# Splitting the softplus sums of a stick-breaking attention in two f32r products, and merging the semaphores of small loads

## The diff under test

In the attention stage the f32 product of the triangle with softplus becomes two f32r products, with the upper part of softplus and with the rest. ScalarE makes the upper part (`high`, a copy), GpSimd the rest (`low`, a subtraction), both one step ahead of `sums`; `sums` waits for `low`. The sums of the later blocks stay f32. In the convolution stage one semaphore serves the conv weights and the two small sample loads, which are issued after the first tile load instead of the third; GpSimd and VectorE begin when all three have landed; the sample part comes one tile earlier. In the gates stage TensorE waits for all three loads instead of the first. In the retention the sample values wait for the sample gates as well, a load that is issued seven loads later.

```diff
--- before.py
+++ after.py
@@ -711,15 +711,18 @@
         suf, om = sb("page_suffix", [128, 2, W]), sb("page_masked", [128, 512])
         s_gate, s_gated = sb("sample_gate", [128, 4, S]), sb("sample_gated", [128, 4, S])
         vtok = sb("vtok", [128, 2, T // 128, 128])
-        ident_r, mask_r = (sb(n, [128, 128], f32r) for n in ("ident_r", "mask_r"))
+        ident_r, mask_r, tri_r = (sb(n, [128, 128], f32r) for n in ("ident_r", "mask_r", "neg_tri_r"))
         zc = sb("zc", [128, 3, 512])
         sp_ = sb("softplus", [128, 3, 512])
+        sp_hi = sb("softplus_hi", [128, 3, 512], f32r)
+        sp_lo = sb("softplus_lo", [128, 3, 512], f32r)
         acc = sb("later_blocks", [128, 4, 512])
         zeros = sb("zeros", [128, 128])
         a = sb("a", [128, 4, 512])
         raw_in, kh_done, qh_done, prepared = ([sem(f"{n}{u}") for u in range(2)] for n in ("raw_in", "kh", "qh", "prep"))
         v_in, gate_in, tables_done, vt_done, vtok_done = (sem(x) for x in ("v_in", "gate_in", "tables", "vt_done", "vtok"))
-        z_done, zc_done, e_done, l_done, sp_done = (sem(x) for x in ("z", "zc", "e", "l", "sp"))
+        z_done, zc_done, e_done, l_done, sp_done, hi_done, lo_done = (
+            sem(x) for x in ("z", "zc", "e", "l", "sp", "sp_hi", "sp_lo"))
         acc_done, sum_done, a_done, av_done, og_done, stored, zeroed = (
             sem(x) for x in ("acc", "sum", "a", "av", "og", "stored", "zeroed"))
         kp_in, vp_in = ([sem(f"{n}{u}") for u in range(2)] for n in ("k_pages_in", "v_pages_in"))
@@ -808,8 +811,9 @@
             def sums(t):
                 n0 = n0_of(t)
                 o = ps[:, ZB + t % NZ, n0:512]
-                pe.wait_ge(sp_done, t + 1)
-                last = pe.matmul(o, k.c("neg_tri"), sp_[:, t % 3, n0:512], start=False, stop=top(t), skip_group_check=True)
+                pe.wait_ge(lo_done, t + 1)
+                pe.matmul(o, tri_r[:, :], sp_hi[:, t % 3, n0:512], start=False, stop=False, skip_group_check=True)
+                last = pe.matmul(o, tri_r[:, :], sp_lo[:, t % 3, n0:512], start=False, stop=top(t), skip_group_check=True)
                 if not top(t):
                     n1 = n0_of(t - 2)
                     pe.wait_ge(acc_done, accs(t - 1))
...
@@ -909,7 +913,7 @@
                 dve.wait_ge(l_done, t + 1)
                 if t >= 3:
                     dve.wait_ge(acc_done, accs(t - 2))
-                    dve.wait_ge(sum_done, t - 2)
+                    dve.wait_ge(lo_done, t - 2)
                 dve.scalar_tensor_tensor(sp_[:, t % 3, n0:512], ps[:, ZB + t % NZ, n0:512], bias(t),
                                          zc[:, t % 3, n0:512], ALU.add, ALU.max).then_inc(sp_done, 1)
 
@@ -1036,6 +1040,13 @@
                 act.wait_ge(e_done, t + 1)
                 act.activation(zt, zt, AF.Ln, bias=k.c("ones")[:, 0:1]).then_inc(l_done, 1)
 
+            def high(t):
+                n0 = n0_of(t)
+                act.wait_ge(sp_done, t + 1)
+                if t >= 3:
+                    act.wait_ge(sum_done, t - 2)
+                act.copy(sp_hi[:, t % 3, n0:512], sp_[:, t % 3, n0:512]).then_inc(hi_done, 1)
+
             def weight(t):
                 n0 = n0_of(t)
                 act.wait_ge(sum_done, t + 1)
@@ -1059,19 +1070,22 @@
 
             act.preload_act_table_set("natural_log_exp_and_others")
             prepare(0, 0)
-            for dst, src in ((ident_r, k.c("ident")), (mask_r, k.sb_mask[:, :])):
+            for dst, src in ((ident_r, k.c("ident")), (mask_r, k.sb_mask[:, :]), (tri_r, k.c("neg_tri"))):
                 act.copy(dst[:, :], src).then_inc(tables_done, 1)
             prepare(0, 1)
             for half in range(2):
                 values(0, half, OB + 1 - half)
             for t in range(3):
                 logarithm(t)
+            high(0)
             for p in range(PAIRS):
                 last_pair, values_too, scores_too = p == PAIRS - 1, p + NW < S, p + NW + 1 < S
                 for s in range(NS):
                     t = NS * p + s
                     if t >= 1:
                         weight(t - 1)
+                    if t + 1 < NT_:
+                        high(t + 1)
                     if t + 3 < NT_:
                         logarithm(t + 3)
                     if s == 0 and p and values_too:
@@ -1105,9 +1119,18 @@
                     last_op = pool.tensor_tensor(new[:, n1:512], old[:, n1:512], x[:, n1:512], ALU.add)
                 last_op.then_inc(acc_done, 1)
 
+            def low(t):
+                n0 = n0_of(t)
+                pool.wait_ge(hi_done, t + 1)
+                pool.tensor_tensor(sp_lo[:, t % 3, n0:512], sp_[:, t % 3, n0:512], sp_hi[:, t % 3, n0:512].bitcast(f32),
+                                   ALU.subtract).then_inc(lo_done, 1)
+
+            low(0)
             for t in range(NT_):
                 if not last_block(t):
                     later(t)
+                if t + 1 < NT_:
+                    low(t + 1)
 
 
 HEAD_MEM, HEAD_Q = 32, 4
...
@@ -1732,12 +1755,12 @@
 
         @block.sync
         def _(sp):
-            sp.dma_start(w[:, :, :], conv_w).then_inc(w_in, 16)
+            sp.dma_start(w[:, :, :], conv_w).then_inc(small_in, 16)
             for n, g in enumerate(order):
                 a = AB_QKV + GROUP * g
                 sp.dma_start(x[:, GROUP * g:GROUP * g + GROUP, TAPS - 1:TAPS - 1 + T],
                              ab[a:a + GROUP, :, 0:T].rearrange("t p n -> p t n")).then_inc(x_in[g], 16)
-                if n == 2:
+                if n == 0:
                     sp.dma_start(new[:, :, :], ab[AB_QKV:AB_QKV + N, :, T:NT].rearrange("t p n -> p t n")).then_inc(small_in, 16)
                     sp.dma_start(buf[:, :, :, :], conv_buf.rearrange("t p s j -> p t s j")).then_inc(small_in, 16)
             sp.wait_ge(tail_done, 1)
@@ -1756,7 +1779,7 @@
         @block.gpsimd
         def _(pool):
             pool.memset(x[:, :, 0:TAPS - 1], 0.0).then_inc(zeroed, 1)
-            pool.wait_ge(w_in, 16)
+            pool.wait_ge(small_in, 48)
             for i in range(GH):
                 for j in range(TAPS):
                     last = pool.tensor_tensor(diag[:, i, j, :], k.c("ident"),
@@ -1790,11 +1813,10 @@
         @block.vector
         def _(dve):
             dve.wait_ge(zeroed, 1)
-            dve.wait_ge(w_in, 16)
+            dve.wait_ge(small_in, 48)
 
             def samples():
 
-                dve.wait_ge(small_in, 32)
                 for j in range(TAPS):
                     src = buf[:, :, :, j] if j < TAPS - 1 else new[:, :, :]
                     ws = w[:, :, j:j + 1].broadcast_to((128, N, S))
@@ -1818,7 +1840,7 @@
                     dve.wait_ge(chain, (TAPS - 1) * t + j)
                     dve.scalar_tensor_tensor(a, x[:, t, j:j + T], w[:, t, j:j + 1], a, ALU.mult,
                                              ALU.add).then_inc(chain if j < TAPS - 1 else conv_done, 1)
-                if t == 1:
+                if t == 0:
                     samples()
             for t in range(NQK):
                 dve.wait_ge(r_done, t + 1)
@@ -1829,20 +1851,15 @@
 
         @block.scalar
         def _(act):
-            def square(t):
-                act.wait_ge(silu_done, t + 1)
-                act.activation(x[:, t, 0:NT], y[:, t, :], AF.Square).then_inc(sq_done, 1)
-
             for t in range(NQK):
                 act.wait_ge(conv_done, t + 1)
                 act.activation(y[:, t, 0:T], acc[:, t % 2, :], AF.Silu).then_inc(silu_done, 1)
-                if t == 1:
+                if t == 0:
                     act.wait_ge(chain_s, 2 * TAPS - 1)
                     act.activation(y[:, :, T:NT], acc_s[:, :, :], AF.Silu).then_inc(silu_s_done, 1)
                     act.wait_ge(silu_s_done, 1)
-                    square(0)
-                if t:
-                    square(t)
+                act.wait_ge(silu_done, t + 1)
+                act.activation(x[:, t, 0:NT], y[:, t, :], AF.Square).then_inc(sq_done, 1)
                 if t % 2:
                     i = t // 2
                     act.wait_ge(pe_conv_done, i + 1)
...
@@ -1915,7 +1932,7 @@
 
         @block.sync
         def _(sp):
-            sp.dma_start(raw[:, :], ab[AB_GATES][0:8, :]).then_inc(gates_in, 16)
+            sp.dma_start(raw[:, :], ab[AB_GATES][0:8, :]).then_inc(loaded, 16)
             sp.dma_start(al[:, :], a_log.broadcast_to((128, GH))).then_inc(loaded, 16)
             sp.dma_start(db[:, :], dt_bias.broadcast_to((128, GH))).then_inc(loaded, 16)
 
@@ -1925,7 +1942,7 @@
 
         @block.tensor
         def _(pe):
-            pe.wait_ge(gates_in, 16)
+            pe.wait_ge(loaded, 48)
             for t in range(NTT):
                 n = min(128, NT - 128 * t)
                 last = pe.transpose(ps[0:n, 0, 8 * t:8 * t + 8], raw[:, 128 * t:128 * t + n], k.c("ident")[0:8, 0:8])
@@ -1952,7 +1969,6 @@
             dve.tensor_copy(gt[:, 0:NCK, :], ps[:, 0, 0:8 * NCK].rearrange("p (t h) -> p t h", h=8)).then_inc(gt_done, 1)
```

(23 more changed lines are left out.)

## The program it belongs to

```python
def stick_breaking_block(q, k, v, bias, q_pos, k_pos):
    z = (jnp.einsum('bqhd,bkhd->bhqk', q, k).astype(jnp.float32) * (SB_HEAD_DIM ** -0.5)
         + bias.astype(jnp.float32)[None, :, None, None])
    mask = k_pos[None, :] < q_pos[:, None]
    log_keep = jnp.where(mask, jax.nn.log_sigmoid(-z), 0.0)
    between = lax.cumsum(log_keep, axis=3, reverse=True) - log_keep
    a = jnp.where(mask, jnp.exp(jax.nn.log_sigmoid(z) + between), 0.0)
    return jnp.einsum('bhqk,bkhd->bqhd', a.astype(v.dtype), v)

def causal_conv(x_new, buf, w):
    xx = jnp.concatenate([buf.astype(x_new.dtype), x_new], axis=1)
    y = lax.conv_general_dilated(xx, w[:, None, :].astype(xx.dtype), window_strides=(1,), padding='VALID',
                                 dimension_numbers=('NWC', 'WIO', 'NWC'), feature_group_count=xx.shape[-1])
    return y, xx[:, xx.shape[1] - (CONV_W - 1):]
...
    conv_out, conv_tail = causal_conv(qkv, conv_buf, conv_w)
    gq, gk, gv = jnp.split(jax.nn.silu(conv_out).astype(jnp.float32), [GDN_HEADS * GDN_DK, 2 * GDN_HEADS * GDN_DK], axis=-1)
    g = -jnp.exp(a_log.astype(jnp.float32)) * jax.nn.softplus(g_a.astype(jnp.float32) + dt_bias.astype(jnp.float32))
...
```

## The kernel as it stood

| what | us |
|---|---|
| median time | 3074.87 |
| profiled execution: its own time | 3074.87 |
| its span | 3073.2 |
| TensorE / VectorE / ScalarE / GpSimd busy over the span | 2780.0 / 1508.4 / 880.5 / 583.9 |
| attention, 583 to 883: TensorE / VectorE / ScalarE / GpSimd busy in 300 us | 263.48 / 208.69 / 169.38 / 87.71 |
| of it 830 to 884, the last pair, without pages: the same in 54 us | 53.16 / 27.37 / 37.74 / 19.91 |
| ScalarE, mean of one 512-column exp, ln, weight in the attention | 0.629 / 0.722 / 0.675 |
| convolution stage: first load issued, first VectorE tile begins, last VectorE tile ends | 889.68 / 895.13 / 958.03 |
| GpSimd begins the diagonal tables of the convolution | 891.33 |
| retention: TensorE begins the sample values, and had waited for their load | 2287.2, 4.8 |
| median time from issue to landing, 512 KB of old retention state / 64 KB of sample gates | 5.4 / 5.5 |

### One profiled run, no edit

One profiled execution on the slowest core, in us unless ns is written; L12 is line 12 of the kernel. 1 busy time (PEld: TensorE's weight loads), 2 busy tenths in 40 slices (PEclk: granted clock), 3 DMA queues, 4 the chain that ended last, 5 costly groups with the idle time before them and its releaser, 6 DMA issues. The chain is left out here.

```text
span 3073.2 us, 45813 instructions
## 1 busy us (share of the span) xinstructions
PE 2780.0 (90%) x17223; PEld 2424.8 (79%) x17223; DVE 1508.4 (49%) x2284; ACT 880.5 (29%) x1522; POOL 583.9 (19%) x544
## 2 busy tenths in 40 slices
PE   7999999888985888799888999999979998999888
PEld 7988888633434888699758999999977778999668
DVE  5367778687554675354234412111128874250434
ACT  5311111454655001233123300001124442231231
POOL 0001222222330222122002222000007622220020
PEclk9999999899997998899999999999989998999999
DMA  7477989776424301232563123222248883314541
GB/s 270 141 254 276 346 331 337 238 211 209 145 94 177 80 21 62 67 110 71 180 212 115 67 92 117 89 94 91 89 138 265 286 258 122 101 56 138 203 161 63
DMA packets 277468, 489.88 MB, mean 159 GB/s; under 512 B 42425, under 2 KB 147514, under 8 KB 276930
## 3 DMA queue, kind: packets, MB, share of 16 engines
q1 hardware_dynamic: 257986, 420.66, 41.2%
q0 software_dynamic: 15120, 51.46, 4.8%
q10 hardware_dynamic: 4176, 15.32, 1.3%
HBM read 378.83 MB, written 112.78 MB: 160 GB/s over the span
## 5 line engine op out<-in xcount | busy, mean ns | idle before, releaser
L604 PE MATMUL ps<-in_hi,w_halves 128*128 128x344 f32 x1536 | 499.0, 325 | 42.1 <-DVE in_lo L543 35.4
L606 PE MATMUL ps<-in_hi,w_halves 128*128 128x344 f32 x1536 | 494.1, 322 | 0.0
L605 PE MATMUL ps<-in_lo,w_halves 128*128 128x344 f32 x1536 | 493.8, 322 | 0.0
L604 PEld LDWEIGHTS ps<-in_hi,w_halves 128*128 128x128 f32 x1536 | 292.4, 190 | 45.5 <-DVE in_lo L543 36.1
L307 PE MATMUL ps<-in_hi,w_halves 128*128 128x344 f32 x960 | 308.4, 321 | 4.9 <-DVE w_halves L272 4.9
L308 PE MATMUL ps<-in_lo,w_halves 128*128 128x344 f32 x960 | 307.7, 320 | 0.0
L309 PE MATMUL ps<-in_hi,w_halves 128*128 128x344 f32 x960 | 307.6, 320 | 0.0
L605 PEld LDWEIGHTS ps<-in_lo,w_halves 128*128 128x128 f32 x1536 | 291.7, 190 | 1.1
L606 PEld LDWEIGHTS ps<-in_hi,w_halves 128*128 128x128 f32 x1536 | 292.0, 190 | 0.0
L411 POOL TENSOR_TENSOR w_halves<-w_raw,w_halves 128x1024 fp32r<-128x1024 f32 x60 | 146.5, 2446 | 736.6 <-ACT w_halves L473 736.6
L1641 PE MATMUL ps<-in_hi,wv_hi 128*128 128x344 f32 x696 | 227.9, 327 | 1.9 <-DVE wv_lo L1489 1.9
(11 more groups left out here) (374 smaller groups left out, 5545.9 us busy)
## 6 DMA issues: line engine op xcount, KB each, us to landing
k_pages<-in_cache_k SPq DMA_DIRECT2D x256, 256.0 KB, 4.7
v_pages<-in_cache_v POOLq DMA_DIRECT2D x160, 256.0 KB, 5.3
v_pages<-in_cache_v SPq DMA_DIRECT2D x96, 256.0 KB, 3.0
w_raw<-in_w_c SPq DMA_DIRECT2D x48, 512.0 KB, 4.3
in_raw<-og SPq DMA_DIRECT2D x120, 172.0 KB, 3.6
cc<-stage SPq DMA_DIRECT2D x40, 516.0 KB, 2.7
kq_raw<-in_w_mem SPq DMA_DIRECT2D x32, 512.0 KB, 4.2
w_words<-in_mem_k SPq DMA_DIRECT2D x16, 1024.0 KB, 6.2
```

The lines of the kernel that those rows point to most:

```text
L604: pe.matmul(acc(n), w_hi[:, t, a:b], h, start=(kt == 0), stop=False)
L605: pe.matmul(acc(n), w_hi[:, t, a:b], l, start=False, stop=False)
L606: last = pe.matmul(acc(n), w_lo[:, t, a:b], h, start=False, stop=(kt == KT - 1))
```

## Expected

TensorE was taken as attention's busiest engine, dense only in the last pair, with latency also pacing pairs 0 to 2. Attention 16, convolution 4, gates 0.5 and retention 4 gave about 25 us more: 3100 us, range 3064 to 3135.

## Measured

Change in run time: +0.55%.

The kernel takes 3096.99 us after the change, the median of 7 runs (3094.98 to 3101.2). The kernel before, run beside it, took 3079.44 us (3074.86 to 3085.84, 7 runs). The ratio is 1.0055, with a 95% interval of 1.0041 to 1.0069: the change made the kernel slower by about 17 us (13 to 21). The profiled execution after took 3100.86 us, so the two profiles differ by 26 us, more than the medians do. Stages are therefore compared one by one, each from an instruction that both kernels have, and the kernel before is also read from runs in which that stage was left alone.

What follows compares the result with a forecast made beforehand.

Steps and rivals of the forecast that it cites:

- The retention was put at +4 us: Start of the retention: sample values wait for a load issued behind some 2 MB, about 4 us slower.
- TensorE's saving was put at 35 us: Attention sums: two f32r products replace one f32 product, saving 0.48 us in each of 72 512-column steps, 35 us of TensorE.
- 26 us of it as saved in the three pairs with page work: Attention, pairs 0 to 2: 26 us saved there, set against up to 56 us of added latency.
- only the last pair is dense: Attention: TensorE is dense only in the last pair, 53 of 54 us; pairs 0 to 2 go by latency too.
- The added latency was put at up to 2 us at some 28 places: Attention, pairs 0 to 2: copy and subtraction between softplus and sums delay TensorE up to 2 us each, 56 us.
- the net loss of the attention stage at 16 us: Attention: added latency outweighs the saving in pairs 0 to 2, likeliest a net loss of 16 us.
- the strongest way to the other side: Attention: three-step lookahead hides both new operations, half of TensorE's 35 us or more comes through; 3055 us.
- Nothing is gained in the last pair: Attention, last pair: TensorE's saving turns into waits, with ScalarE growing from 37.7 to 50 of 54 us; no gain.
- The convolution and gates, 4 and 0.5 us: Convolution: waiting for the conv buffer, issue 4.99 us, delays VectorE's chain by about 4 us; gates stage: 0.5 us.

## Looking back

### Why the prediction was nearly right in its sum and wrong in its terms

The kernel went from 3079 to 3097 us, +17 us (13 to 21); forecast was 3100 us, +25 us over the time before, likeliest slower. The direction and the range hold, and each place that was named as slower is slower. The sum is near by luck in two ways. Its terms were mis-sized in both directions and made up for each other in part, the attention far too dear and the retention too cheap. And it was added to 3075 us, the median of three runs of the kernel before, which is 3079 us over seven; the 8 us too many stand against these 4.6 us.

The main cause of the slowdown is the retention, with half of it, and in the retention one load. With one semaphore for two small loads, TensorE's product with the sample values waits for the sample gates, which it doesn't use, and they are issued seven loads later. With this part of the change alone the kernel took +8.3 us (4.9 to 12.0), the first stretch of the retention 27.4 us instead of 19.3. With the shared semaphore kept and the gates' load issued seven loads earlier that stretch took 21.2 us and the kernel +1.8 us (-0.9 to 4.6). So a shared semaphore by itself costs little here. It costs because it ties the sample values to a load that is issued late; before the change the load was as late, and TensorE didn't wait for it, only GpSimd did. The attention part alone was +3.7 us (0 to 7.4), the convolution and the gates together +4.3 us (1.5 to 7.1). The three add up to 0.53%, against 0.55% for the whole change.

Point by point:

- **The retention was put at +4 us and measured +8.3.** The step was judged by the bytes in front of the load, some 2 MB (2.6 MB by the sizes in the trace). It could be read from the trace of before: the gates were issued at 2289.99 us and take 5.5 us to land, 2295.5; the sample values had begun at 2287.24. The difference is 8.2 us. Seven issues in one queue, of 0.5 to 3.2 us each, held the load back. The Trainium skill, in "DMA: Bandwidth & Descriptors", section "Rules for kernel authors", advises to issue a load early and wait on its semaphore late; the run with the load issued earlier agrees, with 21.2 us instead of 27.4.
- **TensorE's saving was put at 35 us, by 0.96 us for an f32 product of 512 columns and 0.48 for two f32r ones.** It is about 27 us, an estimate from the dense last pair: at the same place in the row the f32 product takes 0.86 us and the two f32r ones 0.47, and the 0.96 us was read behind a product with the values, where either takes 0.10 us more.
- **That the saving does not come through was right, but the sum then counted 26 us of it as saved in the three pairs with page work.** With TensorE's saving alone, and nothing on ScalarE or GpSimd, these pairs took 243.4 us against 243.8 to 244.7, and the last pair gained most, 45.9 us against 49.6. The reason given, that only the last pair is dense, doesn't hold: in pair 2 TensorE is busy for 61 of 64 us, and this pair gained about 1 us (65.4 us against 66.2 to 67.1). In pairs 0 and 1 VectorE is busy for 82% of the time, with the page work and the attention's own operations. And TensorE's granted clock fell when it had less to do, from a mean of 0.91 to 0.82 in pair 0 and from 1.00 to 0.95 in pair 2 (1.2 GHz is the lower of the two levels, 2.4 the higher). Whether VectorE's pace or the lower clock kept the saving away was not taken apart.
- **The added latency was put at up to 2 us at some 28 places, 56 us at most, and the net loss of the attention stage at 16 us,** so some 42 us were charged against the 26 us saved. This step of the sum failed, and its count too. The trace of before has 15 stops of the weight load for softplus and 13 of the product behind it; together they are the 28, but the 13 are the same stops as 13 of the 15. And the price was too high for the 15 as well: the part alone costs 3.7 us, and with the copy and the subtraction alone, the f32 product kept, the stage was only 6.7 us longer (the kernel +7.1, 4.3 to 9.9). The lookahead of three steps, named as the strongest way to the other side, hides nearly all of it in pairs 0 to 2 (+2.2 us). Charge and credit were both too large there, and took each other's place.
- **Nothing is gained in the last pair: right.** It took 51.7 us against 49.6. The saving alone gives 3.7 us (of some 7 us that TensorE saves there), the two operations alone cost 4.1, and both together cost 2.1. There ScalarE went from 34.8 to 43.1 us of 50 and GpSimd from 19.2 to 39.7.
- **The convolution and gates, 4 and 0.5 us, right in their sum** (4.3 us, 1.5 to 7.1). By the stages the convolution is 2 to 4 us longer and the gates 1.2 to 2.3 us, in the kernel with these two stages changed alone. The reason given for the convolution was partly wrong: the issue of the conv buffer, 4.99 us before, takes 1.2 us at its new place behind one tile load, and VectorE's start moves by 2 us and not by 4.

Where TensorE's saving went is thus settled in part: in the pairs with page work it does not come through even with nothing added, for a reason that stays open, and in the last pair the two added operations ate it. TensorE's weight load for the sums waits 57.8 us for GpSimd in the kernel after, where it had waited 16.5 us for softplus; with the two operations added and the f32 product kept it already waits 47.8 us. So most of this wait is the later operand, and it costs the stage 6.7 us only: a sum of waits is not a loss of time.

### What to carry to other kernels

When two loads come to share a semaphore, the cost is the landing of the later one less the time at which the earlier one's user had started, and both stand in the trace of before as issue time plus time to landing; bytes in between are a poor measure. Work taken off the busiest engine counts at most where it is dense, and even there in part (3.7 of some 7 us in the last pair, about 1 in the one before): split a stage into its parts and look at each before the saving is multiplied by all steps. The cost of a matmul is read between neighbours of the same kind before and after. A stop that shows at the weight load and at its product is one stop. A latency added inside a pipeline with lookahead is not to be charged at each wait that is seen; adding it alone, without the saving, measures it.

### What the runs showed of the hardware that was not expected

GpSimd's 512-column subtraction took 1.27 us in the last pair and 1.56 us on average where VectorE also makes page products; the addition of the later blocks went from 1.27 to 1.79 us there, in the kernel that gives GpSimd the subtraction too. The groups of the kernel after for GpSimd, from 590 to 760 us and then from 833 to 886 us:

```profile
L1125 POOL TENSOR_TENSOR softplus_lo<-softplus,softplus_hi 128x512 fp32r<-128x512 f32 x22 | 34.2, 1555 | 31.1 <-ACT softplus_hi L1048 29.7 <-PE ps L820 1.4
L1119 POOL TENSOR_TENSOR later_blocks<-later_blocks,softplus 128x512 f32<-128x512 f32 x12 | 21.5, 1788 | 0.0
```

```profile
L1125 POOL TENSOR_TENSOR softplus_lo<-softplus,softplus_hi 128x512 fp32r<-128x512 f32 x12 | 15.3, 1272 | 1.6 <-ACT softplus_hi L1048 0.8 <-PE ps L820 0.5
L1119 POOL TENSOR_TENSOR later_blocks<-later_blocks,softplus 128x512 f32<-128x512 f32 x6 | 7.7, 1281 | 0.0
```

The Trainium skill, in "SBUF — State Buffer", section "SBUF: two separate sides", says that VectorE and GpSimd share a pair of ports as an exclusive lock, held for a whole instruction by a VectorE operation with two SBUF inputs. The rows agree with it, since the page product reads two SBUF tensors, and VectorE's operations of the last pair read one beside PSUM. Taken one by one the operations show it better than the means. Six of GpSimd's 512-column operations in the stage took 3.25 to 3.34 us; each of them began while a page product ran, and ended 1.1 to 1.2 us behind its end. The others that the timeline shows singly took 1.26 to 1.48 us. The first rows below are one of the six; in the last two a page product begins while a subtraction runs, and takes 3.10 us instead of 2.28:

```profile
637.25 2.28 DVE L937 TENSOR_TENSOR prod<-k_pages,q_rows 128x2048 f32<-128x2048 f32 x1
637.41 3.25 POOL L1125 TENSOR_TENSOR softplus_lo<-softplus,softplus_hi 128x512 fp32r<-128x512 f32 x1 [3.73 <-ACT softplus_hi L1048]
...
652.93 1.28 POOL L1125 TENSOR_TENSOR softplus_lo<-softplus,softplus_hi 128x512 fp32r<-128x512 f32 x1 [1.39 <-PE ps L820]
653.26 3.10 DVE L937 TENSOR_TENSOR prod<-k_pages,q_rows 128x2048 f32<-128x2048 f32 x1 [0.72 <-DMA k_pages<-in_cache_k]
```

TensorE stood 2.93 us for the first of these subtractions. No run here took the products away.

The issue of one and the same small load (144 KB) took 4.99 us behind three tile loads of 1 MB and 1.22 us behind one; over the eight kernels it was 4.99 to 5.68 us at the first place and 1.22 to 1.49 at the second. So in these runs the time that the queue needed to issue a load went with what stood before it, and every load behind it was issued later by so much.
